# A two-layer decoder trunk on one core: the first layer's projections with another load order, warm-up multiplies and another place for the sliding-window queries

## The edit

The identity is the first load of ACT's queue instead of the fourth of SP's; the parameters go ahead of the second tile of x; the first half of the first weight slot comes in two loads of 512 KB; the copy of the router's weights is issued after ScalarE's part of the norm. TensorE multiplies a block of zeros four times before it waits for the identity. The product `rows` takes bank 0 instead of bank 7, and `mv` and `mq` move to other banks. VectorE takes the transposed x over before it forms the squares of the second tile. The first part of the sliding-window queries is formed right after `swa_values(0)`, ahead of the wait for the normalised latents, and the other three parts and `swa_values(1)` move one step ahead; `mq` of pair 0 goes ahead of `mv`, and the wait for `mv` goes to the first use of the values.

```diff
@@ -329,12 +329,12 @@
                 A.plan(("expert", l, i), RING_ORDER[i % ARENA], 2)
         A.plan("gfinal", OUT[0], 1)
 
-        B.plan("rows", 7)
         upto = []
         for l in range(DEPTH):
             for b in range(4):
                 B.plan(("uT", l, "mix", b), b)
             if l == 0:
+                B.plan("rows", 0)
                 for i, b in enumerate((4, 5, 6, 7)):
                     B.plan(("low", i), b)
                 B.plan(("rrow", 0), 3)
@@ -344,9 +344,9 @@
                 for i in range(4):
                     B.plan(("mk", i), i)
                 for i in range(TT):
-                    B.plan(("mv", i), 6 + i)
+                    B.plan(("mv", i), 4 + i)
                 for i in range(4):
-                    B.plan(("mq", i), 7 if i else 6)
+                    B.plan(("mq", i), 7)
                 for i in range(2):
                     B.plan(("swq", i), 6)
                 B.plan(("swv", 1), 7)
@@ -857,13 +857,14 @@
                 A.room(sp, key)
                 A.load(sp.dma_start(A.slot(key), stream[i]), key)
 
-            for tt in range(TT):
-                sp.dma_start(h[:, tt, :], x[0, tt * P:(tt + 1) * P, :]).then_inc(sem(f"x{tt}_loaded"), 16)
+            sp.dma_start(h[:, 0, :], x[0, 0:P, :]).then_inc(sem("x0_loaded"), 16)
             sp.dma_start(par[:, :], params[:, 0:PAR_COLS - D]).then_inc(sem("par_loaded"), 16)
-            sp.dma_start(con[:, 0:P], consts[:, 0:P]).then_inc(sem("ident_loaded"), 16)
+            sp.dma_start(h[:, 1, :], x[0, P:, :]).then_inc(sem("x1_loaded"), 16)
             half = SLOT_COLS // 2
             first = A.slot(("in", 0, 0))
-            sp.dma_start(first[:, 0:half], stream[0, :, 0:half]).then_inc(sem("first_half_landed"), 16)
+            for i in range(2):
+                piece = slice(i * half // 2, (i + 1) * half // 2)
+                sp.dma_start(first[:, piece], stream[0, :, piece]).then_inc(sem(f"quarter{i}_landed"), 16)
             A.load(sp.dma_start(first[:, half:], stream[0, :, half:]), ("in", 0, 0))
             sp.dma_start(con[:, P:], consts[:, P:kept]).then_inc(sem("con_loaded"), 16)
             sp.dma_start(first_layer, consts[:, kept:]).then_inc(sem("con_loaded"), 16)
@@ -933,11 +934,10 @@
         @block.scalar
         def _(act):
             step = Steps(sem("act_step"))
+            act.dma_start(con[:, 0:P], consts[:, 0:P]).then_inc(sem("ident_loaded"), 16)
             act.dma_start(tab[:, :], table).then_inc(sem("tab_loaded"), 16)
             act.dma_start(hot, onehot).then_inc(sem("tab_loaded"), 16)
             act.dma_start(msk, masks).then_inc(sem("tab_loaded"), 16)
-            act.dma_start(router_rows.rearrange("l (p k) n -> p l k n", p=P), router_w)\
-                .then_inc(sem("router_copied"), 16)
 
             def roots_ahead():
 
@@ -1008,6 +1008,8 @@
             for l in range(DEPTH):
                 mix_norm(2 * l)
                 if l == 0:
+                    act.dma_start(router_rows.rearrange("l (p k) n -> p l k n", p=P), router_w)\
+                        .then_inc(sem("router_copied"), 16)
                     src = B.read(act, "ssq")
                     nc.scalar.activation(lowr[:, 0, :], src[:, 0:T], ACT.Sqrt, bias=st[:, 8:9], scale=1.0 / MLA_QR)
                     ins = nc.scalar.activation(lowr[:, 1, :], src[:, T:2 * T], ACT.Sqrt, bias=st[:, 8:9],
@@ -1049,7 +1051,7 @@
                     ins.then_inc(sem("exp_ready"), 1)
 
                 for i in range(STEPS[l]):
-                    if l == 0 and i == 5:
+                    if l == 0 and i == 4:
                         swa_values(1)
                     if l == 1 and i in (8, 9):
                         in1_read(act, nc.scalar, i + 2)
@@ -1091,6 +1093,7 @@
             step = Steps(sem("dve_step"))
             V = nc.vector
             step(dve, V.memset(st[:, 8:9], EPS))
+            V.memset(u[:, 0, 0:T], 0.0)
             V.memset(st[:, 9:10], 0.0).then_inc(sem("eps_ready"), 1)
 
             def bias_over_distances():
@@ -1120,7 +1123,6 @@
                 dve.wait_ge(sem("rstd_ready"), i + 1)
 
             def mix_norm(l):
-                roots(2 * l)
                 if l == 0:
                     dve.wait_ge(sem("par_loaded"), 16)
                 gain = pcol(f"gmix{l}")[:, 0:4].unsqueeze(2).broadcast_to([P, 4, P])
@@ -1129,6 +1131,7 @@
                     ins = V.tensor_tensor(uT[:, 0:4, tt * P:(tt + 1) * P],
                                           src[:, :].rearrange("p (k t) -> p k t", k=4), gain, ALU.mult)
                     B.release(ins, ("uT", l, "mix", 2 * tt))
+                roots(2 * l)
                 if l == 0:
                     bias_over_distances()
                 inverse(2 * l)
@@ -1191,11 +1194,11 @@
                         V.scalar_tensor_tensor(out=low[:, i, :], in0=low[:, i, :], scalar=g,
                                                in1=lowr[:, i // 2, :], op0=ALU.mult, op1=ALU.mult)\
                          .then_inc(sem("lown_ready"), 1)
+                    mla_queries(0)
                     for i in range(TT):
                         src = B.read(dve, ("mv", i))
                         ins = V.tensor_copy(v1[:, i, :], src[:, :])
                         B.release(ins, ("mv", i))
-                    mla_queries(0)
                 else:
                     for i in range(4):
                         in1_read(dve, V, i)
@@ -1264,9 +1267,9 @@
                     if l == 0:
                         if 1 <= i <= 3:
                             mla_queries(i)
-                        if i == 2:
+                        if i == 1:
                             swa_queries(0)
-                        if i == 4:
+                        if i == 3:
                             swa_queries(1)
                         if 8 <= i < 12:
                             into_h("out", i - 8)
@@ -1391,6 +1394,9 @@
 
             for l in range(DEPTH):
                 if l == 0:
+                    pe.wait_ge(sem("eps_ready"), 1)
+                    for _ in range(4):
+                        mm(bank[7][:, 0:T], u[:, 0, 0:P], u[:, 0, 0:T], True, True)
                     pe.wait_ge(sem("ident_loaded"), 16)
                 for tt in range(TT):
                     tile_complete(pe, 2 * l, tt)
@@ -1409,8 +1415,8 @@
                     w = cols(("in", 0, 0))
                     outs = [B.begin(pe, ("low", i)) for i in range(4)]
                     for k in range(KD):
-                        if k == 0:
-                            pe.wait_ge(sem("first_half_landed"), 16)
+                        if k in (0, 2):
+                            pe.wait_ge(sem(f"quarter{k // 2}_landed"), 16)
                         if k == KD // 2:
                             A.arrived(pe, ("in", 0, 0))
                         turned(0, k)
@@ -1456,19 +1462,20 @@
                             B.written(ins, key)
 
                     swa_values(0)
+                    swa_queries(0, 0)
                     pe.wait_ge(sem("kvb_loaded"), 16)
                     pe.wait_ge(sem("lown_ready"), 3)
                     for i in range(4):
                         o = B.begin(pe, ("mk", i))
                         B.written(mm(o[:, 0:T], kv_weights[:, i * P:(i + 1) * P], low[:, 2, :], True, True), ("mk", i))
+                    mla_queries(0)
                     for tt in range(TT):
                         o = B.begin(pe, ("mv", tt))
                         ins = mm(o[:, :], low[:, 2, tt * P:(tt + 1) * P], kv_weights[:, 512:1024], True, True)
                         B.written(ins, ("mv", tt))
-                    mla_queries(0)
                     pe.wait_ge(sem("kr_ready"), 1)
-                    for key in [("mk", i) for i in range(4)] + [("mv", 0), ("mv", 1)]:
-                        B.taken(pe, key)
+                    for i in range(4):
+                        B.taken(pe, ("mk", i))
                 else:
                     def in1_half(n, j):
                         key, side = ("in1", n), n % 2
@@ -1540,6 +1547,9 @@
 
                 def weighted(pair):
                     both = (2 * pair, 2 * pair + 1)
+                    if l == 0 and pair < HEADS // 2:
+                        for tt in range(TT):
+                            B.taken(pe, ("mv", tt))
                     if pair >= HEADS // 2:
                         for tt in range(TT):
                             B.taken(pe, ("swv", tt) if l == 0 else ("in1", 10 + tt))
@@ -1582,11 +1592,10 @@
                     if l == 0:
                         if i < 3:
                             mla_queries(i + 1)
-                        if i < 4:
-                            swa_queries(i // 2, i % 2)
+                            swa_queries((i + 1) // 2, (i + 1) % 2)
+                        if i == 2:
+                            slot_freed(("in", 0, 1))
                         if i == 3:
-                            slot_freed(("in", 0, 1))
-                        if i == 4:
```

## The computation

```python
u = rms_norm(h, norm_mix[0])
cq, ckv, kr, qs, ks, vs = split(u @ w_in, ...)   # 256, 128, 32 | 512, 128, 128 columns
q  = rms_norm(cq, g_q) @ w_qb                    # MLA queries: 8 heads x (64 + 32)
kv = rms_norm(ckv, g_kv) @ w_kvb                 # MLA keys and values: 8 heads x (64 + 64)
o_a = mla_attention(q[..nope], rope(q[..rope]), kv[..nope], rope(kr), kv[..v])
o_b = swa_attention(qs, ks, vs, sinks, rel_table)  # 8 heads, window 128, 2 key heads
h = h + concat([o_a, o_b]) @ w_out
h = h + hier_moe(rms_norm(h, norm_ffn[0]), ...)  # 32 experts, 3 MB of weights each
```

## Baseline

| | before |
|---|---|
| median of 3 runs | 733.37 us (729.5 to 733.96) |
| profiled execution: time, span | 733.42 us, 731.3 us |
| TensorE (PE) busy | 617.6 us, 84% of the span |
| VectorE (DVE), ScalarE (ACT) busy | 264.1 us, 127.2 us |
| bytes moved | 240.74 MB, mean 329 GB/s |
| chain of waits | PE 56%, DMA 22%, the SP queue 14%, DVE 5%, issue 2% |

### Its profile

One profiled execution on the slowest core, in us unless ns is written; L12 is line 12 of the kernel. 1 busy time (PEld: TensorE's weight loads), 2 busy tenths in 40 slices (PEclk: granted clock), 3 DMA queues, 4 the chain that ended last, 5 costly groups with the idle time before them and its releaser, 6 DMA issues.

```text
span 731.3 us, 8286 instructions
## 1 busy us (share of the span) xinstructions
PE 617.6 (84%) x3302; PEld 318.4 (44%) x3302; DVE 264.1 (36%) x743; ACT 127.2 (17%) x294; POOL 13.7 (2%) x16
## 2 busy tenths in 40 slices
PE   5979899799989659696999999997999895785964
PEld 3858645443333223131684875445433341331321
DVE  2244732643445043130310524526344540513204
ACT  2032632221001001010301422313301010100102
POOL 1140000000000000000000000000000000000000
PEclk9989999899999888797999999998999998977978
DMA  9991509879999999999993332379599999999991
GB/s 340 426 362 20 230 29 415 360 300 418 416 414 421 415 418 418 414 421 414 421 371 116 116 115 116 117 281 407 229 423 414 416 419 414 421 414 417 418 400 71
DMA packets 41519, 240.74 MB, mean 329 GB/s; under 512 B 3872, under 2 KB 4368, under 8 KB 23296
## 3 DMA queue, kind: packets, MB, share of 16 engines
q1 hardware_dynamic: 39296, 233.11, 78.3%
q0 software_dynamic: 1792, 6.62, 2.6%
q10 hardware_dynamic: 384, 0.37, 0.2%
HBM read 239.01 MB, written 4.51 MB: 333 GB/s over the span
## 4 chain that ended last, share of the span: by engine, by line
PE 56%; DMA 22%; SPq 14%; DVE 5%; issue 2%; ACT 1%; DVEq 0%; ACTq 0%
PE bank L1349 31%; DMA ring<-in_up 21%; PE bank L705 21%; SPq L817 10%; SPq L823 4%; PE bank L1360 1%; DMA con<-in_consts 1%; PE bank L727 1%; PE bank L1536 1%; ACT scratch L506 0%; PE bank L1538 0%; PE bank L1537 0%; DVE uT L668 0%; DVE u L1113 0%; DVE scratch L554 0%
## 5 line engine op out<-in xcount | busy, mean ns | idle before, releaser
L705 PE MATMUL bank<-ring,uT 128*32 128x512 f32 x1024 | 136.7, 693 | 68.3 <-DMA ring<-in_up 66.3
L705 PEld LDWEIGHTS bank<-ring,uT 128*32 128x32 f32 x1024 | 40.5, 125 | 161.9 <-issue 159.4
L1349 PE MATMUL bank<-uT,ring 128*128 128x256 f32 x400 | 92.5, 390 | 1.5 <-DVE ring L1104 1.2
L1349 PEld LDWEIGHTS bank<-uT,ring 128*128 128x128 f32 x400 | 76.9, 195 | 14.7 <-DVE ring L1104 2.5
L680 DVE TENSOR_TENSOR silhs<-silhs,bank 128x256 f32<-128x256 f32 x16 | 6.7, 421 | 200.8 <-ACT silhs L523 200.8
L705 PE MATMUL bank<-u,sel 128*128 128x512 f32 x128 | 62.3, 631 | 5.2 <-DVE sel L643 5.2
L705 PE MATMUL bank<-uT,wT 128*128 128x512 f32 x128 | 63.0, 615 | 0.2
L705 PE MATMUL bank<-ring,hT 128*32 128x512 f32 x512 | 58.2, 595 | 1.0 <-DVE hT L684 1.0
L1349 PE MATMUL bank<-ring,u 128*128 128x512 f32 x128 | 57.8, 599 | 0.0
L523 ACT ACTIVATE silhs<-bank 128x256 f32<-128x256 f32 x16 | 6.1, 383 | 259.6 <-PE bank L705 259.6
L696 DVE TENSOR_TENSOR h<-h,bank 128x512 f32<-128x512 f32 x64 | 44.0, 688 | 16.3 <-PE bank L705 16.3
(11 more groups left out here) (158 smaller groups left out, 537.5 us busy)
## 6 DMA issues: line engine op xcount, KB each, us to landing
ring<-in_gate SPq DMA_DIRECT2D x64, 1024.0 KB, 19.4
ring<-in_up SPq DMA_DIRECT2D x64, 1024.0 KB, 20.0
ring<-in_down SPq DMA_DIRECT2D x64, 1024.0 KB, 22.8
ring<-in_stream SPq DMA_DIRECT2D x12, 2048.0 KB, 26.8
bias_rows<-short_rows POOLq DMA_DIRECT2D x2, 1536.0 KB, 26.5
ring<-in_stream SPq DMA_DIRECT2D x2, 1024.0 KB, 8.9
ring<-bias_rows POOLq DMA_DIRECT2D x2, 1024.0 KB, 15.1
h<-in_x SPq DMA_DIRECT2D x2, 512.0 KB, 4.7
```

Source lines behind the costliest of these rows:

```text
L705: return nc.tensor.matmul(o, lhsT, rhs, start=start, stop=stop, **kw)
L1349: return carry(nc.tensor.matmul(o, lhsT, rhs, start=start, stop=stop, **kw))
```

## Timing with the edit

The edit saved 1.6% of the run time.

The changed kernel took 719.65 us (median of 4 runs, 719.24 to 720.23) against 733.42 us before (4 runs, 729.5 to 733.96): a ratio of 0.9838, 95% interval 0.9809 to 0.9868. The profiled execution took 719.93 us with a span of 718.0 us, 13.3 us under that of before. TensorE is busy for 607.2 us (617.6 before) and the bytes are the same.

The account below looks back on a forecast made before the run. The prediction took TensorE's order of work, with three holes in it, as the limit in the part changed. Its gains came to 12.8 us, less 1 us: 733.4 - 11.8, about 721.5 us, range 716 to 728.

Parts of the forecast that it names:

- first weight products start earlier: Head: with identity and x sooner, bank 0 and a smaller first weight piece, `low` products start at about 9.5 us: 4.4 us.
- they run at full clock from the start: The 64 `low` records: the zeros should have raised the clock by then, winning about 1.6 of the 2.4 us lost.
- from the latents to the first logits: `mk` and `mq` at full clock, `mq` read no longer after `mv`: about 5.5 us instead of 9.3, gain 3.8 us.
- one query product fewer in the steps: A 3.62 us query product fills the 3.97 us wait for the latents, leaving one fewer in later steps: 3 us counted.
- taken back: Attention steps that become bound by the softmax on VectorE and ScalarE: 1 us taken off the gain.
- The danger that the prediction named: Query weights' slot lands after TensorE reaches it; latents' products queue at low clock, head's gain lost plus some 4 us: 737 us.

## Review

### Why the prediction held, and where its terms were off

The measured outcome, 719.65 us instead of 733.42 (a ratio of 0.9838), comes from TensorE's own order of work in the first 90 us. It had two waits there, ahead of its first weight products and ahead of the products of the normalised latents, and each was paid twice: as time, and as a lower clock for the work behind it. At the start of the mixer's output products the traced execution of the changed kernel is 14.26 us ahead of that of the kernel before. Of this, everything but the query part (loads, zeros, the bank of `rows`, VectorE's order) brought 8.60 us alone, the new order of the latents' products 1.45 on top of that, and the query product in the wait the last 4.21. The gain is passed on because the loads of the experts' weights wait for slots that TensorE's work frees: those that wait for the first used slots resume 12.61 us earlier, exactly as much as the experts' first products are earlier, and the span is 13.3 us shorter.

Point by point, in us:

| step of the prediction | said | measured |
|---|---|---|
| first weight products start earlier | 4.4 | 4.54 (13.96 to 9.42) |
| they run at full clock from the start | 1.6 | 2.79 (16.87 to 14.08) |
| from the latents to the first logits | 3.8 | 4.04 (9.29 to 5.25) |
| one query product fewer in the steps | 3 | 2.91 (11.35 ahead at the first logits, 14.26 at the output products) |
| taken back | 1 | 0.96 (14.26 to 13.3) |

The first step, the earlier start of the weight products, had the right size, but in part by luck, as some of it has another cause. The prediction put it down to the identity and x landing sooner, the bank of `rows` and the smaller first piece of weights; the clock of the work ahead of these products was not in it. With the loads in their old order, and all else changed, the products still started at 10.17 us, so beside the other parts the loads are worth 0.75 us of the 4.54. The rest, by that run's rows against the kernel before: the 16 transposes took 2.05 us instead of 3.68 and the `rows` product 0.81 instead of 1.44, which is 2.26 us of clock; the 1.18 us of waiting until `rows` had been read are gone, by its new bank and VectorE's new order together, which no run took apart; and the identity landed 0.3 us earlier. The parts cover for each other: with the new loads but without the zeros the products started at 10.58 us, which is already 3.38 us earlier than before.

The second step, the clock of the weight products, was mis-sized: 1.6 us said, 2.79 measured. The prediction took 14.5 us for these 64 records at full clock, and they took 14.08. The zeros act on the transposes too: without the zeros the transposes of each tile took 1.94 to 1.97 us instead of 1.10 to 1.16, the weight products started 1.16 us later and took 1.49 us more. The Trainium skill, TensorE: Matmul & The Clock Gate, Part 1: The HAM clock gate, says that "the default state is throttled, and activity releases the throttle"; the trace agrees, with transposes of 128 columns at 0.24 us each without work ahead of them and 0.14 us with four zero products ahead.

The third and fourth steps, the shorter stretch from the latents to the first logits and one query product fewer behind it, held in size. The idle time ahead of the latents' products does cost clock: with the query product put back and nothing in its place, TensorE idled 3.98 us and the next 16 records took 5.38 us instead of 3.69, at a granted clock of 0.61; with eight products of zeros in that wait they took 3.69 us at 1.00. Four kernels, each with one part more of the change, split the stretch. It took 9.29 us in the kernel before; 8.19 with everything but the query part, as the clock there was 0.69 instead of 0.50 after an equal wait (3.96 and 3.97 us), for a reason that no run shows; 6.94 with the first pair's queries ahead of the values and the later wait for the values as well, the wait for the latents still empty, where a wait of 1.09 us for VectorE ahead of the first logits is gone; and 5.25 in the whole change, with the query product in the wait. So of the 4.04 us 1.69 are the clock that the product in the wait keeps up, 1.25 the new order, and 1.10 the clock that was already higher without either. The product's move into the wait took another 2.83 us out of the steps behind (between the first logits and the output products, with the product put back against the whole change).

What was taken back, 1 us said, had the right size at another place, and that is luck. The prediction looked for it in softmax steps; there the moved product of 3.62 us brought 2.91, already in the sum. The loss came behind the routing, where TensorE had idled and worked at a granted clock near 0.50 for longer than before: the eight products that gather the tokens took 6.54 us instead of 5.33, and with eight small ones ahead of them the lead fell by 1.65 us to 12.61. This does not hang on the change: in the traces of the eight kernels, which are equal there, these eight products took 5.33 to 5.44 us in four and 6.39 to 6.66 in the other four. Of the 1.65 us about 0.55 came back by the end of the first layer, where the kernel before formed the first products of its last lot of experts at a clock that started at 0.50, behind its last wait for a load (64 records in 10.04 us), while the changed kernel's last wait there was for a load itself.

The danger that the prediction named, the query weights landing after TensorE needs them, did not come: the query product starts at 30.32 us, right behind the values' product in front of it, without a wait.

What stays open is what differs between executions of one kernel. With everything but the query part the traced time is 9.94 us under that of the kernel before, but the median only 3.99 us under its median: the trace of the kernel before is of an execution 3.35 us above its median of 730.07 us, the other of the fastest of ten, 2.60 us below its median. In the same way the kernel with the old load order is 1.0 us behind the changed kernel in span and 4.0 us in the median, taken on another occasion. So the steps above are shown for the traced executions, and how much of each arrives in the median is not. Traces show that late parts of the kernel run at a granted clock of 0.50 for a varying time after TensorE's idle stretches, 1.2 us apart at the eight products above; that this makes the executions without a trace differ is not shown.

### What to carry to other kernels

Where TensorE waits at a place that sets the end, look also at the products behind the wait: if they take up to twice the time of the same shape elsewhere, independent work moved into the wait can win more than the wait itself. Zeros, where nothing useful is ready, win the clock alone: at the start 2.65 us at the mixer's output products, while in the wait ahead of the latents the 1.46 us that they won at the first logits were not seen in the time (724.54 against 723.97 us). Price a new load order by what the product truly waited for; here a bank's reader and a slow clock held the start as well, and beside them the loads were a sixth of it. Before adding up differences of traces, see where the traced execution lies among all executions of its kernel. Follow a gain to the point where the next stage's loads resume, since a wait behind it can take a part back.

### What the runs showed of the hardware

The granted clock of the profile reads 1.00 from the first microsecond, but the kernel before ran its transposes in those windows at 0.23 us each (16 in 3.68 us) against 0.145 (8 in 1.16 us) behind the zero products: here the granted clock did not show the slow start, and the duration of a record of known shape did. Products of zeros raised the clock at the start: with four of them the transposes behind took 1.10 and 1.16 us, without them 1.94 and 1.97. In the wait they held it as well as real products did: 1.00 through the latents' products with either. And the clock behind a wait can differ from kernel to kernel though the wait is equal: 0.50 in the kernel before and 0.69 with everything but the query part, after 3.97 and 3.96 us.
